# Convolution inputs C and U of the second token half formed together by seven half products

### What does this kernel compute?

```python
h = rms_norm(x, norm_mix)
proj = h @ w_in      # B_a | C_a | u_a | u_p | q_x | g_a | g_p | g_x, 1024 columns each
y_a = (b_a * causal_depthwise_conv(c_a * u_a, conv_w)) @ w_conv_out        # width 3
y_p = (pooled(u_p) @ w_pool) * pool_scale
y_x = softmax(q @ k^T / 16) @ v @ w_xattn_out                              # 256 memory tokens, 4 heads
merged = sigmoid(g_a) * y_a + sigmoid(g_p) * y_p + sigmoid(g_x) * y_x
x = x + merged @ w_out
h = rms_norm(x, norm_ffn)
x = x + (silu(h @ w_gate) * (h @ w_up)) @ w_down
out = rms_norm(x, norm_final)
```

### Which lines change?

The pair scheme gets a third user, "C", whose even matrix is C and whose odd one is U of half 1's convolution: per chunk 28 matmuls in place of 32, and new steps on the other engines (four weight sums, two adds for U on VectorE; a copy of P1, kept P5, kept P1+P6 on ScalarE). The sums of h are made in two parts within the merge of half 0 (chunks 6 and 7) and not within chunks 4 to 7 of the convolution; the first weight sums are made in chunk 7 of that merge too. The PE's waits for sums are split by name. The exponentials of the softmax, the weight sums and the taps stand in a new order, and the last softmax and probabilities of half 1 stand within the first chunk of `merge_pairs`.

```diff
-    pair_tiles = {"X": atoms(32, 2), "A": atoms(34, 2)}
+    pair_sets = {"C": ((1, C_A), (1, U_A)), "X": ((1, G_X), None), "A": ((1, G_A), (1, G_P))}
...
+    def pair_sum(q, j, n):
         k = ("T1", "T2", "T3", "T4").index(n)
+        if q == "C":
+            tile = T[5][:, 0:TM].bitcast(BF16) if j < 4 else atoms(38, 2)
+        else:
+            tile = atoms(32 if q == "X" else 34, 2)
+        return tile[:, k * 512:(k + 1) * 512]
+
+    def pair_kept(q):
+        return T[4][:, 0:TM] if q == "C" else xb(3)
+
+    def pair_odd_tile(q, j):
+        if q == "C":
+            return T[6][:, 0:TM] if j < 4 else xb(2)
+        return T[4][:, HALO:TH] if q == "X" else T[1][:, 0:TM]
...
         def pair_begin(q, j):
...
-            pe.wait_ge(*at("pair sums", q, j))
-            pe.wait_ge(*at("h sums"))
+            for i in range(NT):
+                pe.wait_ge(*at("h", 1, i))
             pair_product(q, "P1", j, b, pair_plain(even, 0, j), h_plain(0, 0), True)
             room((q + " odd", j), 1, b + 2)
-            pair_product(q, "P5", j, b + 2, pair_summed(q, "T1"), h_summed("S1"), True)
+            pe.wait_ge(*at("T1", q, j))
+            h_ready("h S1")
+            pair_product(q, "P5", j, b + 2, pair_summed(q, j, "T1"), h_summed("S1"), True)
...
# TensorE, half 1's convolution
-        for j in range(2):
-            conv(1, j, *[(lambda i=i: o_tile(0, i)) for i in range(3 * j, 3 * j + 3)])
-        conv(1, 2, lambda: o_tile(0, 6), lambda: o_tile(0, 7))
-        conv(1, 3)
-        for j in range(4, 8):
-            k = 2 * (j - 4)
-            conv(1, j, a=lambda k=k: score(1, k), c=lambda k=k: score(1, k + 1))
+        for j in range(8):
+            pair_begin("C", j)
+            pair_middle("C", j)
+            if j < 3:
+                o_tile(0, 3 * j)
+            elif j >= 4:
+                score(1, 2 * (j - 4))
+            if j != 3:
+                pair_end("C", j)
+            if j < 3:
+                o_tile(0, 3 * j + 1)
+            project("B", 1, j, ("in", 1, B_A, j // 2), "conv_ps")
+            if j == 3:
+                pair_end("C", j)
+            if j < 2:
+                o_tile(0, 3 * j + 2)
+            elif j >= 4:
+                score(1, 2 * (j - 4) + 1)
# ScalarE
-        for j in range(4):
-            keep_c(1, j)
...
-        for j in range(4, 8):
-            keep_c(1, j)
-            softmax(1, 2 * (j - 4))
-            tap0(1, j)
-            softmax(1, 2 * (j - 4) + 1)
+        for j in range(4):
+            pair_keep("C", j)
+            pair_keep_2("C", j)
+            keep_pair_c(j)
+            if 3 * j < NT:
+                o_norm(3 * j)
+            tap0(1, j)
+            for i in range(3 * j + 1, min(3 * j + 3, NT)):
+                o_norm(i)
+        for j in range(4, 8):
+            pair_keep("C", j)
+            pair_keep_2("C", j)
+            if j > 4:
+                softmax(1, 2 * (j - 4) - 1)
+            keep_pair_c(j)
+            tap0(1, j)
+            softmax(1, 2 * (j - 4))
...
         def merge_pairs(j):
             pair_keep("X", j)
             pair_keep_2("X", j)
+            if j == 0:
+                softmax(1, NT - 1)
# VectorE, merge of half 0
             p_added(hf, j, po)
+            if j == 6:
+                h_sum(0)
+            if j == 7:
+                pair_sums("C", 0)
+                h_sum(1)
             x_merged(hf, j)
# VectorE, half 1's convolution
         for j in range(4):
-            if 3 * j <= NT + 1:
-                o_step(3 * j)
+            pair_odd("C", j, 1)
+            pair_odd("C", j, 2)
+            o_step(3 * j)
+            pair_sums("C", j + 1)
             c_times_u(1, j)
             if j < 3:
                 o_step(3 * j + 1)
+            taps(1, j)
             times_b(1, j)
             if j < 3:
                 o_step(3 * j + 2)
         for j in range(4, 8):
             k = 2 * (j - 4)
             if k:
+                probabilities(1, k - 2)
+                maximum(1, k - 1)
+            pair_odd("C", j, 1)
+            pair_odd("C", j, 2)
+            if k:
                 probabilities(1, k - 1)
             maximum(1, k)
+            if j < 7:
+                pair_sums("C", j + 1)
             c_times_u(1, j)
+            taps(1, j)
             times_b(1, j)
-            probabilities(1, k)
-            maximum(1, k + 1)
-            h_sum(("S1", "S3", "S2", "S4")[j - 4])
             if j >= 6:
                 pair_sums(("X", "A")[j - 6], 0)
+        probabilities(1, NT - 2)
+        maximum(1, NT - 1)
...
# VectorE, merge_pairs(0), behind the two adds of X
+            if j == 0:
+                probabilities(1, NT - 1)
```

More of the change, by code:

```diff
@@ L333, in emit @@
     h_sums = {"S1": atoms(40, 2), "S2": atoms(42, 2), "S3": wx[1], "S4": wx[0]}
-    pair_tiles = {"X": atoms(32, 2), "A": atoms(34, 2)}
+    pair_sets = {"C": ((1, C_A), (1, U_A)), "X": ((1, G_X), None), "A": ((1, G_A), (1, G_P))}
     def pair_slots(q, g):
-        return (("in", 1, G_X, g), ("PC", 1, g)) if q == "X" else (("in", 1, G_A, g), ("in", 1, G_P, g))
-    def pair_sum(q, n):
+        return tuple(("PC", 1, g) if p is None else ("in",) + p + (g,) for p in pair_sets[q])
+    def pair_sum(q, j, n):
         k = ("T1", "T2", "T3", "T4").index(n)
-        return pair_tiles[q][:, k * 512:(k + 1) * 512]
+        if q == "C":
[9 more added lines that the diff above has]
+        return T[4][:, HALO:TH] if q == "X" else T[1][:, 0:TM]
     def pair_block(slot, kh, j):
@@ L347, in h_block @@
         return HB[:, kh * 4:(kh + 1) * 4, tk * 512:(tk + 1) * 512]
-    pair_kept = xb(3)
     def x_quarter(tk, kh, p):
@@ L508, in pair_plain, with pair_summed @@
             return lambda k: lw(slot, kh * 4 + k, j % 2 * P)
-        def pair_summed(q, n):
-            return lambda k: pair_sum(q, n)[:, k * P:(k + 1) * P]
+        def pair_summed(q, j, n):
+            return lambda k: pair_sum(q, j, n)[:, k * P:(k + 1) * P]
         def h_plain(tk, kh):
@@ L517, in h_summed, with h_ready @@
             return lambda k: h_sums[n][:, k * 512:(k + 1) * 512]
+        def h_ready(name):
+            for part in range(2):
+                pe.wait_ge(*at(name, part))
         def pair_begin(q, j):
@@ L535, in pair_middle @@
             pe.wait_ge(*at(q + "P1 copied", j))
-            pair_product(q, "P6", j, b + 1, pair_summed(q, "T2"), h_summed("S2"), False)
+            pe.wait_ge(*at("T2", q, j))
+            h_ready("h S2")
+            pair_product(q, "P6", j, b + 1, pair_summed(q, j, "T2"), h_summed("S2"), False)
+            pe.wait_ge(*at("pair sums", q, j))
             pair_product(q, "P2", j, b, pair_plain(even, 1, j), h_plain(0, 1), False, *([("used", even)] if j % 2 else []))
             pe.wait_ge(*at(q + "P5 kept", j))
+            pe.wait_ge(*at("loaded", odd))
+            h_ready("h sums")
             pair_product(q, "P3", j, b + 2, pair_plain(odd, 1, j), h_summed("S4"), False, *([("used", odd)] if j % 2 else []))
             pe.wait_ge(*at(q + "P1+P6 kept", j))
-            pair_product(q, "P7", j, b + 1, pair_summed(q, "T3"), h_summed("S3"), False)
+            pe.wait_ge(*at("T3", q, j))
+            h_ready("h S3")
+            pair_product(q, "P7", j, b + 1, pair_summed(q, j, "T3"), h_summed("S3"), False)
         def pair_end(q, j):
             pe.wait_ge(*at(q + " odd 2", j))
-            pair_product(q, "P4", j, banks.base[(q + " seeded", j)], pair_summed(q, "T4"), h_plain(1, 1), False)
+            pair_product(q, "P4", j, banks.base[(q + " seeded", j)], pair_summed(q, j, "T4"), h_plain(1, 1), False)
         def merge_pairs(j):
@@ L828, in softmax @@
             elif hf == 1:
-                act.wait_ge(*at("merged", 0, 7))
+                act.wait_ge(*(at("CU", 1, 3) if i else at("CP4", 3)))
             else:
@@ L927, in o_norm @@
             norm2(("c", 0, i), ("o", i), xb(i))
-        for j in range(4):
-            keep_c(1, j)
-            if 3 * j < NT:
-                o_norm(3 * j)
-            tap0(1, j)
-            for i in range(3 * j + 1, min(3 * j + 3, NT)):
-                o_norm(i)
-        for j in range(4, 8):
-            keep_c(1, j)
-            softmax(1, 2 * (j - 4))
-            tap0(1, j)
-            softmax(1, 2 * (j - 4) + 1)
         def pair_keep(q, j):
@@ L947, in pair_keep @@
             act.wait_ge(*at(q + "P5", j))
-            if q == "A":
+            if q == "C":
+                act.wait_ge(*(at("C odd 2", j - 1) if j else at("pooled", 0, 7)))
+            elif q == "A":
                 act.wait_ge(*at("X odd 2", j))
@@ L954, in pair_keep, with keep_pair_c @@
                 act.wait_ge(*at("normed", "o", NT - 1))
-            fn(pair_kept[:, L], bank(b + 2), AF.Copy).then_inc(*done("pair_act", (q + "P5 kept", j)))
+            fn(pair_kept(q)[:, L], bank(b + 2), AF.Copy).then_inc(*done("pair_act", (q + "P5 kept", j)))
         def pair_keep_2(q, j):
             act.wait_ge(*at(q + "P6", j))
```

(85 more changed lines are left out.)

### What did one profiled run look like?

How to read it: one execution, slowest core, us unless ns; L and a number is a source line. 1 busy time by engine, 2 the same in 40 slices (tenths; PEclk the granted TensorE clock), 3 DMA queues, 4 the chain that set the end, 5 groups by cost and what they waited for, 6 DMA issues and landing times.

```text
span 1096.6 us, 15264 instructions; the slowest of 8 cores (1093.0 to 1096.6 us)
## 1 busy us (share of the span) xinstructions
PE 1073.2 (98%) x5334; PEld 518.9 (47%) x5334; DVE 658.3 (60%) x834; ACT 386.2 (35%) x656; POOL 79.1 (7%) x153
## 2 busy tenths in 40 slices
PE   6999999999999999989999999999999999999997
PEld 3666555454544444434444444444444444444444
DVE  5535455365665665667889975466646556666223
ACT  5434343424212233333333342244434144444111
POOL 2101100101011010000010010021000000000000
PEclk9999999999999999999999999999999999999999
DMA  8999793388587979152354298499999544510232
GB/s 241 174 179 184 108 228 64 79 172 149 101 142 202 244 172 191 29 97 38 79 115 78 41 195 170 152 183 170 174 187 247 167 102 80 94 20 1 83 109 97
DMA packets 78922, 146.38 MB, mean 133 GB/s; under 512 B 46571, under 2 KB 46571, under 8 KB 78592
## 3 DMA queue, kind: packets, MB, share of 16 engines
q0 software_dynamic: 21456, 77.64, 42.3%
q1 hardware_dynamic: 57392, 67.78, 21.9%
HBM read 185.27 MB, written 23.07 MB: 190 GB/s over the span
## 4 chain that ended last, share of the span: by engine, by line
PE 90%; DVE 3%; ACT 2%; issue 2%; DMA 1%; SPq 0%; DVEq 0%; ACTq 0%
PE ps L377 59%; PE ps L578 23%; PE ps L504 8%; DVE tmp L1087 1%; ACT tmp L738 1%; DMA arena<-x 1%; DVE tmp L1158 1%; ACT tmp L796 0%; DVE smx L1188 0%; PE ps L390 0%; ACT L738 0%; ACT hA L738 0%; DVE kT L1087 0%; DVE hb L1090 0%; DVEq L78 0%
## 5 line engine op out<-in xcount | busy, mean ns | idle before, releaser
L738 ACT ACTIVATE tmp<-ps 128x1024 f32<-128x1024 f32 (+4 forms) x208 | 167.7, 828 | 183.1 <-PE ps L377 120.0
L1087 DVE TENSOR_TENSOR tmp<-ps,tmp 128x512 f32<-128x512 f32 (+3 forms) x154 | 138.9, 906 | 155.5 <-PE ps L377 140.5
L377 PE MATMUL ps<-arena,ring 128*128 128x512 bf16 (+1 forms) x1088 | 222.7, 360 | 0.2 <-ACT tmp L738 0.2
L377 PE MATMUL ps<-hA,ring 128*128 128x512 bf16 (+4 forms) x1088 | 202.0, 344 | 3.0 <-ACT hA L738 2.5
L377 PE MATMUL ps<-arena 128*128 128x512 bf16 (+1 forms) x854 | 181.6, 374 | 0.0
L377 PEld LDWEIGHTS ps<-arena,ring 128*128 128x128 bf16 x1088 | 106.4, 98 | 109.5 <-issue 0.5
L377 PEld LDWEIGHTS ps<-hA,ring 128*128 128x128 bf16 x1088 | 105.8, 98 | 92.9 <-issue 5.1
L377 PEld LDWEIGHTS ps<-arena 128*128 128x128 bf16 x854 | 83.5, 98 | 96.3
L578 PE MATMUL ps<-hA,ring 128*128 128x512 bf16 x528 | 128.3, 379 | 0.5 <-DVE vT L1087 0.5
L1087 DVE TENSOR_TENSOR arena<-tmp 128x1024 bf16<-128x1024 f32 x68 | 83.3, 1225 | 51.1 <-ACT tmp L738 47.7
L738 ACT ACTIVATE ps<-ps 128x512 f32<-128x512 f32 x60 | 34.9, 582 | 189.5 <-PE ps L578 143.3
(11 more groups left out here) (104 smaller groups left out, 912.4 us busy)
## 6 DMA issues: line engine op xcount, KB each, us to landing
ring<-w_in POOLq DMA_DIRECT2D x48, 512.0 KB, 13.4
ring<-w_gate_up POOLq DMA_DIRECT2D x44, 512.0 KB, 11.7
arena<-x SPq DMA_DIRECT2D x32, 512.0 KB, 8.8
tmp<-x_scr SPq DMA_DIRECT2D x24, 512.0 KB, 5.5
x_scr<-arena SPq DMA_DIRECT2D x16, 512.0 KB, 5.8
out<-tmp SPq DMA_DIRECT2D x15, 512.0 KB, 3.0
arena<-w_down POOLq DMA_DIRECT2D x11, 512.0 KB, 34.9
ring<-w_kv POOLq DMA_DIRECT2D x8, 512.0 KB, 17.9
```

What stands on the lines that cost most here:

```text
L377: ins = engine.matmul(o, l, r, start=s0, stop=s1)
L738: return engine.activation(out=out, in_=in_, func=func, **kw)
L1087: return engine.tensor_tensor(out=out, in0=in0, in1=in1, op=op)
```

### What were the times without the change?

| what | value |
|---|---|
| time, median of 3 runs | 1098.42 us (1097.84 to 1098.78) |
| the profiled execution: its time | 1098.19 us |
| its span, slowest core (all cores) | 1096.6 us (1093.0 to 1096.6 us) |
| TensorE (PE) busy | 1073.2 us, 98% |
| VectorE (DVE) busy | 658.3 us, 60% |
| ScalarE (ACT) busy | 386.2 us, 35% |
| chain that ended last | PE 90%, DVE 3%, ACT 2%, issue 2%, DMA 1% |

### What was predicted before the run?

TensorE was taken to bound the kernel in half 1's convolution; 12.8 us taken away against 11.5 us added gave about 1.3 us net gain, so 1097.1 us was forecast, range 1091.5 to 1101.5.

### Faster or slower?

Slower: a run takes 1.2% more time than it did.

The changed kernel takes 1110.83 us (median; 1110.47 to 1112.44) against 1098.6 us for the kernel before in the same runs: ratio 1.0118, 95% interval 1.0105 to 1.0131, so 12.2 us slower. TensorE's busy time is the same to the digit, 1073.2 us, with 32 matmuls fewer (5302 in place of 5334); its share of the chain that ended last fell from 90% to 83%, and VectorE, issue and ScalarE took the difference.

What follows compares the result with a forecast made beforehand.

Steps and rivals of the forecast that it cites:

- What the change takes away: Half 1's convolution and the merge behind it: 32 fewer matmuls, a vanished gap and faster matmuls save 12.8 us together.
- the gap ahead of the merge: Before the merge of half 1: TensorE's 4.16 us wait for the last sum of h goes, that sum being made earlier.
- The further 1.7 us: Eight matmuls behind the gap before half 1's merge: they took 3.45 us at a low clock, forecast 1.7 us less.
- the second wait, the last softmax: In the merge of half 1: the last softmax, now placed there, adds 1 us.
- The gap at the start, 2.5 us: Start of half 1's convolution: the fifth product waits for the second part of the first h sum, about 2.5 us added.
- Chunks 1 and 2, where ScalarE's copy stands behind the norm of an output tile, 6 us: Half 1's convolution: the first half product's copy waits behind that norm, 2 to 4 us twice, 6 in all.
- The late residual add: Chunks 1 and 2: VectorE, loaded with new adds, comes late to the residual add, enlarging the 6 us; no separate size.
- the other chunks: Half 1's convolution outside chunks 1 and 2: waits for the copy of the first half product add about 1 us.
- low clocks behind the new gaps: Matmuls behind the new TensorE gaps: a lower clock there may cost 1 us.
- the strongest counter-case of the prediction: Three new gaps each bring the low clock, 1.7 us each; those behind norms are 4 us; end at 1101 us.

### Why was the prediction wrong?

The change cost 12.2 us (1098.6 to 1110.83) where 1.3 us of gain were forecast, with 1101.5 as the upper end. The main cause is the order in which ScalarE takes its instructions: in chunks 1, 2 and 4 of the convolution its copy of the first half product stands behind an instruction that waits for VectorE, and TensorE waits 3.2 to 3.5 us for that copy each time, in part with a low clock behind it. With two norms moved behind the copies and nothing else changed, the changed kernel took 8.0 us less, and with one tap moved 3.5 us less. With both moves, a sum of h made earlier on VectorE and all the work kept, it took 1096.28 us, 0.18% less than before (ratio 0.9972 to 0.9991), where the change had made it 1.18% slower.

- **What the change takes away: right for the matmuls and the gap.** 6.9 us for 32 matmuls and 4.2 us for the gap ahead of the merge were forecast; both are gone. The further 1.7 us, for matmuls that ran at a low clock behind that gap, came too (the mean granted clock of the merge's first chunk is 1.00 where it was 0.90), but new waits of 0.49 and 0.84 us took them back, and the chunk takes 17.79 us where it took 17.82. For the second wait, the last softmax, 1 us was allowed; the first, for a PSUM bank that B of the last convolution chunk holds until it is multiplied, was not in the sum.
- **The gap at the start, 2.5 us: mechanism right, size in part by luck.** It is 2.24 us. The forecast's own terms (the branches' sum done at 345.2, 1.2 for four weight sums, 0.6 for the part of the h sum, TensorE ready at 345.3) add up to 1.7 us, and it wrote 2.5. It could be avoided in part: with the second part of the h sums placed where VectorE is idle, and the norms and the tap moved as well, TensorE waited 1.61 us on one core and 0.43 on another, and no low clock followed.
- **Chunks 1 and 2, where ScalarE's copy stands behind the norm of an output tile, 6 us: mechanism and size right.** The gaps are 3.46 and 3.22 us. With the norm moved behind the copies they fell to 0.36 or less and the kernel took 1103.43 us, 8.0 us less. The late residual add is the smaller part: with it moved up 1.46 and 0.94 us of the gaps went, and 2.9 us of the time.
- **The step that failed first: one cause was looked for in two chunks only.** For the other chunks the prediction allowed about 1 us. They cost some 6.6: the gaps below, 4.7 us with one of 0.24, and smaller waits. Chunk 4 has the same wait as chunks 1 and 2, 3.21 us, behind the first tap of chunk 3: chunk 3 has no output tile to fill the time, and its C is closed only after B. An estimated 1 us of it comes from VectorE, which waited 4.05 us for a store ahead of the product that the tap needs. Behind it chunk 5 waits 1.23 us for a bank that the late softmax holds. With that tap moved the kernel took 3.5 us less. The list of what stands ahead of each copy was to be read for all eight chunks.
- **The second step that failed, by about as much: the clock.** One microsecond was allowed for low clocks behind the new gaps. Three stretches lost 6.4 us to it, at mean granted clocks of 0.82, 0.70 and 0.84; four matmuls took up to 1.7 us there in place of 0.86, which is 1.2 GHz in place of 2.4. The kernel before had shown the price, 1.7 us behind one gap, and the strongest counter-case of the prediction did set it at 1.7 for each of three gaps, with 4 us for each gap behind a norm. It put the end at 1101, but by its own terms (12.8 us taken away, 2.5 + 8 + 2 + 5.1 added to 1098.4) it comes to 1103.2, above the range's upper end; chunk 4 was missing there too.
- **Not foreseen: 1.7 us at the start of the feed-forward.** Its first chunk uses fixed PSUM banks, 0 to 2. By the kernel's allocation the last two products of the merge now lie on banks 0 to 3, where they lay on 3 to 6, and TensorE waits 0.90 and 1.33 us for VectorE to empty them. The kernel before waits 0.52 us there, for a sum of weights. This is read from the allocation and from what ended the waits; no run changed the banks alone.

The added work by itself was not the cause. VectorE does 21.7 us more and ScalarE 13.5 us more over the kernel, but with the order mended they are as busy in the convolution as before the mending (103.32 and 57.20 us against 104.95 and 57.10), and the stretch is 15.7 us shorter. ScalarE was idle for 5.13 us just ahead of the norm that held the copy. The Trainium skill, page "TensorE: Matmul & The Clock Gate", section "Architectural detail: the array is 16× 32×32, not 1× 128×128", says that the queues of ScalarE and VectorE are strictly first in, first out; the traces agree, as in chunk 1 the copy, ready near 368.7 us, began at 372.17, behind a norm that could not begin before 370.82.

Why the kernel with the moves gains 2.0 us and not the 11 that went away is seen in its trace: its 608 matmuls are worth 131.0 us of a stretch of 137.84. 4.1 us are gaps. The other 2.7 are the pipeline's ends at these gaps and waits of up to 0.3 us, most of them between the fifth and the sixth product, where a copy of 0.58 us and its signals have to fit into four matmuls. So the stretch is 4.6 us shorter than in the kernel before, and the 1.7 us at the feed-forward stay.

### What carries over to other kernels?

When a stage that only streamed is cut into steps that hand results between engines, each copy in the hand-over becomes urgent, and what stands ahead of it in that engine's program counts, not how busy the engine is: write down, for every step and not for one typical step, the instruction ahead of the urgent one and what that one waits for. A gap of 2 to 4 us on TensorE is to be priced with the low clock that can follow it, here up to 3 us more. And where a rotating allocation of banks meets a fixed one, a change of the count upstream can move the collision, as the allocation suggests here.

### What did the runs show of the hardware?

The low clock doesn't follow from the length of a gap alone. In the profiled execution of the changed kernel the slowest core (core 3) kept a granted clock of 1.00 behind its gap of 3.46 us in chunk 1, while behind the 2.24 us in chunk 0 the mean over the chunk's first 9.4 us fell to 0.82. In the same execution all eight cores have the gap of 3.45 or 3.46 us in chunk 1; slow matmuls follow it on five of them and not on the other three. The same is seen in a kernel that differs only in that one tap stands behind the copies of chunk 4: there, on core 1, four matmuls behind that gap take 1.86 and 1.91 us where 1.02 is the length at full clock:

```profile
372.52 1.86 PE L514 MATMUL ps<-arena,tmp 128*128 128x512 bf16 x4 [3.45 <-ACT ps L772]
374.18 1.91 PE L514 MATMUL ps<-arena,ring 128*128 128x512 bf16 x4
```

So a gap's price varies between cores of equal work, from its own length to its length and some 3 us, and the slowest core sets the time.
